# A mixture-of-experts trunk: the router works from raw rows, and the first job's tokens are gathered by selection products

**Profile.** One profiled execution on the slowest core, in us unless ns is written; L12 is line 12 of the kernel. 1 busy time (PEld: TensorE's weight loads), 2 busy tenths in 40 slices (PEclk: granted clock), 3 DMA queues, 4 the chain that ended last, 5 costly groups with the idle time before them and its releaser, 6 DMA issues.

```text
span 1304.2 us, 18939 instructions
## 1 busy us (share of the span) xinstructions
PE 1237.2 (95%) x6530; PEld 1019.9 (78%) x6530; DVE 939.1 (72%) x1330; ACT 843.1 (65%) x1157; POOL 141.2 (11%) x124
## 2 busy tenths in 40 slices
PE   5999889999989897699999999999999999999996
PEld 4677489999867765588888888888888888888885
DVE  0265355555423933699899899999998999999995
ACT  3247344444322652488878878887887887887884
POOL 2005300000000161110110110110110200200000
PEclk9999989999989997799999999999999999999999
DMA  7642525555426107499999999999999999999993
GB/s 247 194 129 73 174 99 179 179 180 191 165 62 198 66 18 276 155 346 396 367 385 387 365 384 381 370 378 380 377 383 369 380 381 371 386 384 368 364 389 92
DMA packets 120317, 357.63 MB, mean 274 GB/s; under 512 B 5393, under 2 KB 30153, under 8 KB 120276
## 3 DMA queue, kind: packets, MB, share of 16 engines
q1 hardware_dynamic: 115168, 346.24, 71.7%
q0 software_dynamic: 3072, 10.55, 3.1%
q10 hardware_dynamic: 2036, 0.29, 0.1%
HBM read 350.76 MB, written 6.30 MB: 274 GB/s over the span
## 4 chain that ended last, share of the span: by engine, by line
issue 55%; PE 31%; POOL 5%; ACT 3%; DVE 3%; DMA 2%; ACTq 1%; POOLq 0%; DVEq 0%
PE bank L1370 5%; PE bank L1628 5%; PE bank L1528 4%; PE bank L1614 3%; PE bank L1376 3%; PE bank L1615 3%; PE bank L1618 3%; POOL stamp L571 2%; POOL out_dram L597 1%; DMA hrows<-hrow 1%; DMA gain<-in_norm_g_dram 1%; POOL xrow L578 1%; PE bank L1424 1%; DVE arena L1046 0%; ACT arena L744 0%
## 5 line engine op out<-in xcount | busy, mean ns | idle before, releaser
L1254 DVE TENSOR_TENSOR wl<-ring,wh 128x1024 fp32r<-128x1024 f32 (+2 forms) x576 | 633.4, 1132 | 64.7 <-ACT wh L859 44.7
L859 ACT ACTIVATE wh<-ring 128x1024 fp32r<-128x1024 f32 (+2 forms) x576 | 558.7, 988 | 133.4 <-PE bank L1682 126.7
L1677 PE MATMUL bank<-wh,xgh 128*128 128x512 f32 (+1 forms) x768 | 229.0, 379 | 2.8 <-DVE xgl L1261 2.8
L1679 PE MATMUL bank<-wh,xgl 128*128 128x512 f32 (+1 forms) x768 | 224.8, 374 | 0.0
L1682 PE MATMUL bank<-wl,xgh 128*128 128x512 f32 (+1 forms) x768 | 224.5, 373 | 0.0
L1679 PEld LDWEIGHTS bank<-wh,xgl 128*128 128x128 f32 x768 | 136.0, 189 | 27.0
L1682 PEld LDWEIGHTS bank<-wl,xgh 128*128 128x128 f32 x768 | 135.6, 189 | 26.6
L1677 PEld LDWEIGHTS bank<-wh,xgh 128*128 128x128 f32 x768 | 134.6, 189 | 26.7 <-DVE xgl L1261 3.2
L1174 DVE TENSOR_TENSOR wl<-ring,wh 128x1024 fp32r<-128x1024 f32 x66 | 80.2, 1224 | 69.5 <-ACT wh L827 69.5
L827 ACT ACTIVATE wh<-ring 128x1024 fp32r<-128x1024 f32 x66 | 69.2, 1058 | 76.6 <-PE bank L1618 57.0
L1677 PE MATMUL bank<-wh,ehidTh 128*128 128x512 f32 x352 | 113.4, 396 | 0.0
(11 more groups left out here) (289 smaller groups left out, 1357.9 us busy)
## 6 DMA issues: line engine op xcount, KB each, us to landing
ring<-in_moe_w_gate_dram SPq DMA_DIRECT2D x32, 2048.0 KB, 9.8
ring<-in_moe_w_up_dram SPq DMA_DIRECT2D x32, 2048.0 KB, 9.6
ring<-in_moe_w_down_dram SPq DMA_DIRECT2D x32, 2048.0 KB, 10.4
ring<-in_moe_w_gate_dram SPq DMA_DIRECT2D x16, 1536.0 KB, 7.6
ring<-in_moe_w_up_dram SPq DMA_DIRECT2D x16, 1536.0 KB, 9.7
ring<-in_moe_w_down_dram SPq DMA_DIRECT2D x8, 3072.0 KB, 14.2
ring<-in_w_in_dram SPq DMA_DIRECT2D x8, 2048.0 KB, 8.2
ring<-in_ffn_w_gate_dram SPq DMA_DIRECT2D x11, 1024.0 KB, 5.5
```

The costliest lines, as they stand in the source:

```text
L859: act.activation(unit_in(wh, u), unit_source(u), ACT.Copy).then_inc(S["wh_ready"], 1)
L1254: dve.tensor_tensor(unit_in(wl, u), unit_source(u), unit_in(wh, u).bitcast(F32), ALU.subtract)\
L1677: mm(b[:, 0:hi - lo], high, h[:, lo:hi], start=first, stop=False, skip_group_check=True)
L1679: mm(b[:, 0:hi - lo], low, h[:, lo:hi], start=False, stop=False, skip_group_check=True)
```

**Starting point.**

- median of 3 runs: 1306.38 us (1306.25 to 1307.51)
- the profiled execution: 1306.26 us, its span 1304.2 us
- TensorE busy: 1237.2 us, 95%
- VectorE busy: 939.1 us, 72%
- ScalarE busy: 843.1 us, 65%
- GpSimd busy: 141.2 us, 11%
- chain that ended last: issue 55%, TensorE 31%, GpSimd 5%
- mean granted clock of TensorE: 0.977

**Reference program.**

```python
x = x + mix @ w_out[l]
h = rms_norm(x, norm2_g[l])       # x * rsqrt(mean(x*x) + 1e-6) * g
logits = h @ w_router             # 256 x 8
top_vals, top_idx = lax.top_k(logits, 2)
weights = softmax(top_vals)
# each expert e takes the rows of h that chose it, in blocks of 128:
# y = (silu(h_e @ w_gate[e]) * (h_e @ w_up[e])) @ w_down[e]
# x[token] += weight * y
```

**Modification.**

- The router's logits come from the rows of x that are not normed yet, block 1 first and then block 0 in halves of 512 columns. The gain is multiplied into the router's weights in the first layer. The factor 1/rms of a row doesn't change which experts it chooses; it enters as the scale of the exponential in the softmax. ScalarE's squares, roots and copies of the transposes are ordered by row block.
- Block 1's transposes stand on TensorE ahead of the last output product.
- GpSimd loads the gain while the mixing stage still runs, multiplies x with it, and ScalarE scales the result by 1/rms into `hrow`.
- The first job's rows aren't stored and fetched: TensorE forms them, transposed, as products of `hrow` with `selM` (`gather_first`). The row numbers of the first job are formed after unit 3.
- Rank sums are taken in one bank with a matrix `fold` = 1 - 2 x `before`, and the job table is filled with fewer and wider operations, `jobs_ready` before the weights' part of it. The splits of the first four units stand before the router's work on VectorE, with the copies on ScalarE before the root.
- Piece p of the mixing stages takes slot p mod 3 where it took (p + 2) mod 3, so the last three mixing pieces lie in slots 0, 1, 2.

```diff
         def piece_at(p):
-            return ring[:, (p + 2) % SLOTS, :]
+            return ring[:, p % SLOTS, :]
...
-                    a = (p + 2) % SLOTS * SLOT
+                    a = p % SLOTS * SLOT
...
                 gelu_end(1)
+                if l > 0:
+                    pool.wait_ge(S["o_done"], 2 * L)
+                    pool.dma_start(gain2[:, :], norm2_g[1:2, :].partition_broadcast(P)).then_inc(S["gain_loaded"], 16)
                 pool.wait_ge(S["scan_ready"], 4 * L)
                 link(pool.tensor_tensor(xc, gT, tt, ALU.mult))
                 pool.tensor_tensor(tt, xc, xc, ALU.mult).then_inc(S["ysq_ready"], 1)
 
-            pool.wait_ge(S["x_mixed"], 4 * DEPTH)
-            pool.dma_start(gain2[:, :], norm2_g[1:2, :].partition_broadcast(P)).then_inc(S["gain_loaded"], 16)
             pool.wait_ge(S["gain_loaded"], 16)
-            for t in range(NT):
-                pool.wait_ge(S["norm_ready"], 2 * 3 + t + 1)
-                pool.tensor_tensor(hrow[:, t, :], xn[:, t, :], gain2[:, :], ALU.mult).then_inc(S["gx_ready"], 1)
+            pool.wait_ge(S["x_mixed"], 4 * DEPTH - 2)
+            pool.tensor_tensor(hrow[:, 1, :], xs[:, 1, :], gain2[:, :], ALU.mult).then_inc(S["xgain_ready"], 1)
+            for c in range(2):
+                pool.wait_ge(S["x_mixed"], 4 * DEPTH - 1 + c)
+                d = slice(c * 512, (c + 1) * 512)
+                pool.tensor_tensor(hrow[:, 0, d], xs[:, 0, d], gain2[:, d], ALU.mult).then_inc(S["xgain_ready"], 1)
...
-            fetch(0)
-            pool.wait_ge(S["xrow_loaded"], 16)
+            pool.wait_ge(S["row_ready"], 1)
             now()
...
-                norm_root(2 * l + 1)
-                if l > 0:
-                    norm_turned(2 * l + 1, R_G2 + 8 * l)
...
+                    act.wait_ge(S["ymix_ready"], 4 * L)
                     for u in range(USLOTS):
                         high(0, u, True)
-                    act.wait_ge(S["texp_in"], 1)
-                    act.activation(wt[:, 0:2], wt[:, 0:2], ACT.Exp).then_inc(S["texp"], 1)
+                    act.wait_ge(S["x_mixed"], 4 * L - 2)
+                    link(act.activation(xn[:, 1, :], xs[:, 1, :], ACT.Square, accum_out=ssq[:, 1:2]))
+                    act.activation(rstd[:, 1:2], ssq[:, 1:2], ACT.Sqrt, scale=1.0 / D, bias=cEPS[:, :]).then_inc(S["root_done"], 1)
+                    for c in range(2):
+                        act.wait_ge(S["normT_done"], 13 + c)
+                        act.activation(xT1[:, 4 * c:4 * c + 4, :], bank[6 + c][:, :].rearrange("p (k t) -> p k t", k=4), ACT.Copy)\
+                           .then_inc(S["hT_act"], 1)
+                    act.wait_ge(S["x_mixed"], 4 * L - 1)
+                    link(act.activation(xn[:, 1, 0:512], xs[:, 0, 0:512], ACT.Square, accum_out=half_sq[:, 0:1]))
+                    link(act.activation(half_sq[:, 1:2], half_sq[:, 0:1], ACT.Identity, scale=1.0 / D, bias=cEPS[:, :]))
+                    act.wait_ge(S["normT_done"], 15)
+                    act.activation(xT0[:, 0:4, :], bank[2][:, :].rearrange("p (k t) -> p k t", k=4), ACT.Copy).then_inc(S["hT_act"], 1)
+                    act.wait_ge(S["x_mixed"], 4 * L)
+                    link(act.activation(xn[:, 1, 512:D], xs[:, 0, 512:D], ACT.Square, accum_out=ssq[:, 0:1]))
+                    act.wait_ge(S["normT_done"], 16)
+                    act.activation(xT0[:, 4:8, :], bank[3][:, :].rearrange("p (k t) -> p k t", k=4), ACT.Copy).then_inc(S["hT_act"], 1)
+                    act.activation(rstd[:, 0:1], ssq[:, 0:1], ACT.Sqrt, scale=1.0 / D, bias=half_sq[:, 1:2]).then_inc(S["root_done"], 1)
+                    for p in range(NT):
+                        t = ROWS[p]
+                        act.wait_ge(S["xgain_ready"], 2 * p + 1)
+                        act.wait_ge(S["rstd_ready"], p + 1)
+                        act.activation(hrow[:, t, :], hrow[:, t, :], ACT.Copy, scale=rstd[:, t:t + 1]).then_inc(S["gx_ready"], 1)
+                    act.wait_ge(S["texp_in"], NT)
+                    for t in range(NT):
+                        act.activation(wt[:, t:t + 1], wt[:, t:t + 1], ACT.Exp, scale=rstd[:, t:t + 1]).then_inc(S["texp"], 1)
                     tokens_high(0)
...
+                if l == 0:
+                    gain = par[:, R_G2 + 8:R_G2 + 16].rearrange("p (k a) -> p k a", a=1).to_broadcast([P, KD, NE])
+                    link(dve.tensor_tensor(rw[:, :, :], rw[:, :, :], gain, ALU.mult))
...
+                for c in range(2):
+                    x_add(1, 0, c)
+                if l == 0:
                     for c in range(2):
-                        x_add(1, p, c)
-                dve.wait_ge(S["x_mixed"], 4 * L)
-                norm(2 * l + 1, R_G2 + 8 * l)
+                        x_add(1, 1, c)
+                    dve.wait_ge(S["x_mixed"], 4 * L)
+                    norm(2 * l + 1, R_G2 + 8 * l)
...
-                dve.wait_ge(S["log_done"], 1)
+                eid = slot_id[:, 0:NE]
+                rest(0, 0, True)
+                rest(0, 1, True)
+                x_add(1, 1, 0)
+                link(dve.memset(table, 0.0))
                 for t in range(NT):
...
+                rest(0, 3, True)
+                dve.wait_ge(S["root_done"], 4)
+                dve.reciprocal(rstd[:, 1:2], rstd[:, 1:2]).then_inc(S["rstd_ready"], 1)
+                x_add(1, 1, 1)
+                def chosen(p):
+                    t = ROWS[p]
+                    dve.wait_ge(S["log_done"], p + 1)
+                    b = bank[(5, 4)[p]][:, 0:NE]
+                    link(dve.max(top8[:, t, :], b))
+                    link(dve.max_index(idx8[:, t, :], top8[:, t, :], b))
+                    dve.tensor_tensor(wt[:, t:t + 1], top8[:, t, 1:2], top8[:, t, 0:1], ALU.subtract).then_inc(S["texp_in"], 1)
+                    link(dve.tensor_copy(idxf[:, t, 0:2], idx8[:, t, 0:2]))
+                    link(dve.tensor_tensor(oh[:, t], slot_id[:, 0:2 * NE].rearrange("p (k e) -> p k e", k=2)[:, 0:1, :].to_broadcast([P, 2, NE]),
+                                           idxf[:, t, 0:2].rearrange("p (k a) -> p k a", a=1).to_broadcast([P, 2, NE]), ALU.is_equal))
+                    m = (memb1, memb0)[p]
+                    n = (3, 2)[p]
+                    a, b = (oh[:, t, k:k + 1, :].to_broadcast([P, n, NE]) for k in range(2))
+                    ins = dve.tensor_tensor(m, a, b, ALU.add)
+                    if p == 0:
+                        link(ins)
+                        ins = dve.tensor_scalar(m[:, 1, :], m[:, 1, :], -1.0, None, ALU.mult)
+                    ins.then_inc(S["pos_in"], 1)
+                    dve.wait_ge(S["pos_in"], p + 1)
+                chosen(0)
+                link(dve.tensor_scalar(absent[:, 1, :], memb1[:, 0, :], -1.0, 1.0, ALU.mult, ALU.add))
+                chosen(1)
+                dve.wait_ge(S["root_done"], 5)
+                dve.reciprocal(rstd[:, 0:1], rstd[:, 0:1]).then_inc(S["rstd_ready"], 1)
+                link(dve.tensor_scalar(absent[:, 0, :], memb0[:, 0, :], -1.0, 1.0, ALU.mult, ALU.add))
+                dve.wait_ge(S["pos_done"], 1)
+                turn = bank[6][:, 8:40].rearrange("p (t e) -> p t e", t=NT)[:, :, 0:NE]
+                ahead = bank[6][:, 0:64].rearrange("p (t e) -> p t e", t=NT)[:, :, 0:NE]
+                link(dve.tensor_tensor(junk, turn, absent, ALU.mult))
+                link(dve.tensor_tensor(pos, junk, ahead, ALU.add))
+                def select(place):
...
+                select([pos[:, t, 0:1] for t in range(NT)])
...
+                link(dve.tensor_tensor(pick, each_over(rank), slot_id[:, 1:1 + OVER].rearrange("p (o a) -> p o a", a=1).to_broadcast(three),
+                                       ALU.is_equal))
+                link(dve.tensor_tensor(pick, pick, each_over(over), ALU.mult))
+                link(dve.tensor_tensor(picked[:, :, 0, :], pick, each_over(eid), ALU.mult))
+                link(dve.tensor_reduce(jobf[:, NE + 1:NE + 1 + OVER], picked[:, :, 0, :], AX, ALU.add))
+                dve.tensor_copy(jobi[:, 0:JOBS + 1], jobf).then_inc(S["jobs_ready"], 1)
+                link(dve.tensor_copy(table[:, 0:NE, 0:NT], pos.rearrange("p t e -> p e t")))
...
+                dve.wait_ge(S["texp"], NT)
...
+                dve.tensor_copy(job[:, 3:6:2], wexp[:, :, 0]).then_inc(S["job_ready"], 1)
+                link(dve.tensor_copy(table[:, 0:NE, 3:6:2], wexp.rearrange("p t e -> p e t")))
...
-                dve.wait_ge(S["pos_done"], 1)
-                count = bank[4][:, 48:56].rearrange("p (a b) -> p a b", a=1).to_broadcast([P, NT, NE])
-                ahead = bank[4][:, 32:48].rearrange("p (a b) -> p a b", a=NT)
-                link(dve.tensor_copy(pos, ahead))
-                link(dve.scalar_tensor_tensor(junk, pos, -2.0, count, ALU.mult, ALU.add))
-                link(dve.tensor_tensor(junk, junk, absent, ALU.mult))
-                link(dve.tensor_tensor(junk, junk, tail, ALU.add))
-                link(dve.tensor_tensor(pos, pos, junk, ALU.add))
```

(170 more changed lines are left out.)

34 lines of the change are left out of this document (5 added, 29 removed).

**Effect.** The kernel now needs 1.4% less time.

| | before | after |
|---|---|---|
| median | 1306.95 us (1306.25 to 1307.6, 4 runs) | 1288.92 us (1287.92 to 1289.8, 4 runs) |
| ratio | | 0.9862, 95% interval 0.9845 to 0.9879 |
| the profiled execution | 1306.26 us, span 1304.2 us | 1289.8 us, span 1288.0 us |
| TensorE busy | 1237.2 us, 95% | 1237.3 us, 96% |
| mean granted clock | 0.977 | 0.985 |

The change gained 18.0 us, where 12.5 were forecast. TensorE's busy time is the same to 0.1 us and the span is 16.2 us shorter, so in the sum it is idle time that went away.

The account below looks back on a forecast made before the run. It took a serial chain of gain load, gain multiply, row store and fetch as the bound. Logits near 510, selection 4.5, gather 7.4 and split 2 put the first expert product near 524, saving 12.5: 1294.0 us, range 1290.0 to 1298.5.

Parts of the forecast that it names:

- an earlier start carries to the end: Expert loop: TensorE is busy for the whole of each 96 us stretch, so a start shift should carry straight through.
- the gain load, gain multiply, row store and fetch bound the kernel before: Between last row product (501.3 us) and first expert product (536.51): a serial chain of these, 8.41, 4.67, 11.59, then fetch.
- the store costs 11.6 us: Row store ahead of the fetch: counted as 11.59 us of the serial chain, taken out by the change.
- x complete near 504: Last row sum, ahead of the router: waits behind VectorE's splits, so x is complete near 504 us.
- The transposes between the out products: First row block's transposes, placed between the last two out products: add about 1.9 us.
- The router behind x: After the last row sum: half the logit products, transposes and copies remain; logits near 510 (before 516.9), selection near 514.5.
- from there to the selection matrix: From logits to selection: choosing, rank sums and selection need 4.5 us with merged operations, where they took 6.2.
- The gather at half clock, 7.4 us: Before the first expert product: 16 products of 128 columns, 32 instructions of about 0.23 us at half clock.
- a router at full clock: Range case: if the clock stays full through the router, the expert start comes 4 us earlier.

**Why it gained more than forecast.**

The main cause of the outcome: the first expert product came 15.8 us earlier after the last out products begin, which are the last part of x (33.42 us behind them, before 49.25), and the loop behind it, bound by TensorE, kept its pace of 463 instructions in 96 us and passed this on whole. It came earlier because two chains ahead of it were cut together: the router's, whose selection matrix was used 26.3 us behind that mark instead of 35.9, and the store and fetch of the first job's rows. The products of the first two units (blocks of 128 x 1024 expert weights) also ran at the full clock of 2.4 GHz instead of half, 2.2 us more. Point by point:

- **That an earlier start carries to the end: right.** 15.8 and 2.2 make 18.0, which is what the medians say (1306.95 and 1288.92 us; the interval allows 15.8 to 20.3).
- **That the gain load, gain multiply, row store and fetch bound the kernel before: half right.** Two chains ended within 1.7 us of each other, and the one through the fetch was not the last. The first half of the fetched rows' high part was ready at 533.5 us, and VectorE was busy with the job table and unit splits until 535.17. With only the gather, the early gain load and the early splits put into the kernel before it took 1299.94 us, and the first expert product stood 44.7 us behind the mark; with only the fetch put back into the kernel after, 1297.33 and 39.7 us. Neither of the two takes the whole, since each leaves the other chain standing. What the early gain load, the router on raw rows and the merged rank operations are worth one by one was not measured.
- **That the store costs 11.6 us: a time among other transfers, read as a cost of its own.** It was asked for 12 to 14 us after 6 MB of expert weights and 1 MB of x. With the ring slots of the mixing pieces shifted, as the change does, three of the four first pieces are asked for 13 to 17 us sooner, only 3 MB stood in the 10 us ahead of the store, and it landed in 4.0 us; with slots and fetch both put back it took 13.7 and the kernel 1303.92 us. The gain load's 8.4 us look the same, though no run moved it alone: it took 3.8 when none of the weights was on its way. The shift is thus worth 6.6 us by the medians, 7.3 by the ratios, to a kernel that fetches, and in a kernel that gathers it is within noise (1290.01 us with the slots alone put back, by ratio 0.9851 beside 0.9862).
- **x complete near 504, about 2 us later than before: too early.** Measured from the out products, x was complete 3.75 us later than before. The transposes between the out products cost 0.9, not 1.9; the rest was VectorE, which had splits of units in its queue ahead of the sums, one of them 3.4 us long instead of 1.2.
- **The router behind x: right only in its sum, by two misses that cancel.** x was complete 1.8 us later than forecast, and from there to the logits it took 3.9 us where 6 were forecast. So, set back by the 2.0 us by which the out products begin later in this profile (a lag that stands almost whole at the kernel's first products), the logits were done at 509.7, forecast near 510. From there to the selection matrix it took 3.8 (forecast 4.5).
- **The gather at half clock, 7.4 us: failed.** It took 5.75. The granted clock over it was 0.65 in the mean: 0.50 until 519 us, and full before it ended.
- **The step that failed most: the clock at the first expert products was left out of the sum.** The forecast knew that the router ran at half clock and let only the range speak of it, with 4 us for a router at full clock. The last part of the router stayed at half clock (0.50 from 510 to 515 us); what changed was the clock behind it. Before, TensorE idled 7.5 us for the fetched rows, and the first two units took 5.03 us; after, they follow the gather and take 2.86. The kernel before with idle time filled by unread products up to the first expert product took 0.998 of its time (0.9971 to 0.999), with the first product in the same place and the two units in 2.85 us.

In sum: 12.5 forecast, 3.3 for a start that was still earlier (gather 1.6, shorter choice, selection and split the rest), 2.2 for the clock, gives 18.0. The clock's two terms are 3.8 of the 5.5 that were missing.

By the Trainium skill, page "TensorE: Matmul & The Clock Gate", section "What's actually happening", the array's default is the throttled state and activity releases it. By that rule the trace agrees: the first units at 5.03 us behind an idle stretch and 2.86 behind the gather.

One thing stays open. By their ratios the runs with the fetch back, the gather alone, the slots back, and both fetch and slots back lie 1.3 to 2.4 us further from the kernel before than their distances and first units add up to (for the fetch put back 9.9 us by the trace, 11.5 by the ratio). The kernel before took 1308.1 to 1308.4 us in their series, where it took 1306.95 beside the whole change; held against 1306.95, all four lie within 0.4 us of their traces. So the surplus looks like one of the kernel before in the later series, and why it was slower there is not known.

**What to carry to other kernels.**

Before a transfer's time is put into a sum, look at what else was asked for around it: 1 MB took 11.6 us behind 7 MB and 4.0 behind 3 MB, so moving the big loads may do what removing the small one does. When a chain is cut, list the end of every other chain at the same join: here the chain through VectorE ended 1.7 us after the one through the fetch, and would have stood with the fetch gone. And where TensorE starts a long stage out of idleness, count the half clock as a price of the idle stretch; here work that fed it up to the stage removed it, and work that filled only the first part of the gap gained nothing (0.9994).

**What the runs showed of the hardware.**

- The clock was lost again in a short gap. In the run with four unread products ahead of the transposes the granted clock was 1.00 from 530 to 535 us and 0.53 in the next 5 us; TensorE had stood idle for 3.66 us, from 533.3 to 536.97.
- Small products left the clock low: in the router of the kernel before TensorE was busy for 8.24 of 10 us with products of 8 columns, at a granted clock of 0.50. Under the gather's 32 instructions of 128 columns, which left no gap between them, it rose from 0.50 to full, and behind them it was 1.00.

```profile
510.00:520.00 10.00, 8.24 (x39) 8.14 (x39) 2.82 (x20) 3.27 (x4) 4.66 (x2) 0.50 1.03 415
```

- VectorE and GpSimd held each other up. Of the first four unit splits of the kernel after, three took 1.22 us and one 3.44:

```profile
L1194 DVE TENSOR_TENSOR wl<-ring,wh x4: 1215/1221/3435, 497.1 to 505.9; 128x1024 fp32r<-128x1024 f32 x4
```
```profile
497.34 3.26 POOL L577 TENSOR_TENSOR hrow<-xs,gain 128x1024 f32<-128x1024 f32 x1 [9.97 <-DVE xs L1120]
```

GpSimd's multiply with the gain, which took 2.33 us in the kernel before (4.66 for two), ran from 497.34 to 500.60 and took 3.26; the two splits beside it, begun at 497.11, ended at 501.68 after 4.57 us instead of 2.4. The waiting shows as a longer duration, not as idle time. The Trainium skill, page "SBUF — State Buffer", section "Who interferes with whom", says that a VectorE instruction with two SBUF inputs contends with a GpSimd instruction that reads SBUF. By that rule the trace agrees: the multiply is 0.9 longer, about what was left of the first split (1.0) when it was issued, and the second split 2.2 longer, about the multiply's own time (2.3). That each waited for the other's whole instruction is read from these durations; no run here took the two apart. The late sum of x is in part this.
